# Expert stage of a hybrid decoder layer: the down biases' products moved ahead of the first expert, their transfers behind the first weights

### What does this kernel compute?

```python
def _moe(h, w_router, b_router, w_gate, b_gate, w_up, b_up, w_down, b_down):
    logits = (h @ w_router + b_router).astype(jnp.float32)
    top_val, top_idx = lax.top_k(logits, TOP_K)
    top_w = jax.nn.softmax(top_val, axis=-1)
    ...
    def expert(args):
        xi, e = args
        gate = jnp.minimum(xi @ w_gate[e] + b_gate[e], SWIGLU_LIMIT)
        up = jnp.clip(xi @ w_up[e] + b_up[e], -SWIGLU_LIMIT, SWIGLU_LIMIT)
        return ((up + 1.0) * gate * jax.nn.sigmoid(SWIGLU_ALPHA * gate)) @ w_down[e] + b_down[e]

    y = lax.map(expert, (xb, blk_e)).reshape(n_blk * bm, dm)
    return jax.ops.segment_sum(y[dest] * w_s[:, None], tok_s, num_segments=n_tok)
```

### What was edited?

SyncE asks for expert 1's gate and up weights first and for the bias tables behind them. The products of the down biases leave turn 0 and stand ahead of it, before the gate and up biases of turn 0, in banks 4, 5, 2 and 3, with VectorE's adds ahead of its loop. `ysb` and `comb` are set to zero by GpSimd, so that turn 0 runs `combine` like every other turn; the waits on the semaphores that this raises count one more.

```diff
@@ sync
+            for name in ("gate", "up"):
+                for h in range(2):
+                    load_half(sp, name, 1, h, name + "1")
             sp.dma_start(bdn[:, :], i["b_down"][0]).then_inc(S["bdn_in"], 16)
             for n, name in enumerate(("gate", "up")):
                 sp.dma_start(bgu[NEXP * n:NEXP * n + NEXP, :], i["b_" + name][0]).then_inc(S["bgu_in"], 16)
-            for name in ("gate", "up"):
-                for h in range(2):
-                    load_half(sp, name, 1, h, name + "1")
@@ gpsimd
             nc.gpsimd.iota(rowi, [[2, NROW]], 0, 0).then_inc(S["rowi"], 1)
+            nc.gpsimd.memset(ysb[:, :], 0.0).then_inc(S["down_evac"], 1)
+            nc.gpsimd.memset(comb[:, :], 0.0).then_inc(S["comb_set"], 1)
             gather(0)
@@ tensor (EARLY = [(4, 5), (2, 3), (4, 5)])
             last.then_inc(S["weT_full"], 1)
+            pe.wait_ge(S["weT"], 1)
+            pe.wait_ge(S["bdn_in"], 16)
+            for t in range(3):
+                if t == 2:
+                    pe.wait_ge(S["bd0_added"], 1)
+                for a in range(2):
+                    last = mm(bank[EARLY[t][a]][0:ROWS_T[t], :], weT[:, P * t:P * t + ROWS_T[t]], bdn[:, 512 * a:512 * a + 512],
+                              start=True, stop=True)
+                last.then_inc(S["bd_full"], 1)
             pe.wait_ge(S["bgu_in"], 32)
             biases(0)
 
-            def expert(turn, loads, extra="", rows=combine):
+            def expert(turn, loads, extra=""):
...
-                if rows is combine:
-                    pe.wait_ge(S["down_evac"], turn)
-                    pe.wait_ge(S["comb_set"], turn)
-                    pe.wait_ge(S["added2"], turn)
-                rows(0, (4, 5)).then_inc(S["comb0"], 1)
+                pe.wait_ge(S["down_evac"], turn + 1)
+                pe.wait_ge(S["comb_set"], turn + 1)
+                pe.wait_ge(S["added2"], turn + 1)
+                combine(0, (4, 5)).then_inc(S["comb0"], 1)
...
-            pe.wait_ge(S["weT"], 1)
-            pe.wait_ge(S["bdn_in"], 16)
-            expert(0, 1, "", down_biases)
+            expert(0, 1)
@@ vector
             onehot(1, 1)
+            for t in range(3):
+                dve.wait_ge(S["bd_full"], t + 1)
+                add(t, EARLY[t]).then_inc(S["added2" if t == 2 else f"bd{t}_added"], 1)
             dve.wait_ge(S["rowf"], 1)
```

More of the change, by code:

```diff
@@ L1564, in build @@
     rowi = sig[:, :].bitcast(I32)[:, 0:NROW]
+    EARLY = [(4, 5), (2, 3), (4, 5)]
     LATE = [(4, 5), (2, 6), (3, 7)]
@@ L1666, in combine @@
                 return last
[L1668 to L1673, removed]
             lists(0, 0)
@@ L1697, in expert @@
                 pe.wait_ge(S["added0"], turn + 1)
-                rows(1, (4, 5)).then_inc(S["comb1"], 1)
+                combine(1, (4, 5)).then_inc(S["comb1"], 1)
                 product(turn, loads, "up", 1, xT, "up" + extra)
@@ L1701, in expert @@
                 pe.sem_inc(S["added1_seen"], 1)
-                rows(2, (4, 5)).then_inc(S["comb2"], 1)
+                combine(2, (4, 5)).then_inc(S["comb2"], 1)
                 pe.wait_ge(S["h_act"], turn + 1)
@@ L1717, in _ @@
                 expert(turn, turn)
-            pe.wait_ge(S["down_evac"], n)
-            pe.wait_ge(S["comb_set"], n)
-            pe.wait_ge(S["added2"], n)
+            pe.wait_ge(S["down_evac"], n + 1)
+            pe.wait_ge(S["comb_set"], n + 1)
+            pe.wait_ge(S["added2"], n + 1)
             pe.wait_ge(S["lcol"], n + 1)
@@ L1812, in _ @@
                 ts(comb[:, :], rowf[:, :], lcol[:, 0:1], lcol[:, 1:2], ALU.is_equal, ALU.mult).then_inc(S["comb_set"], 1)
-                dve.wait_ge(S["comb_set"], turn + 1)
+                dve.wait_ge(S["comb_set"], turn + 2)
                 columns()
```

### Where does the old version spend its time?

One profiled execution on the slowest core, in us unless ns is written; L12 is line 12 of the kernel. 1 busy time (PEld: TensorE's weight loads), 2 busy tenths in 40 slices (PEclk: granted clock), 3 DMA queues, 4 the chain that ended last, 5 costly groups with the idle time before them and its releaser, 6 DMA issues.

```text
span 1582.8 us, 17359 instructions
## 1 busy us (share of the span) xinstructions
PE 1424.2 (90%) x6556; PEld 660.1 (42%) x6556; DVE 545.0 (34%) x1096; ACT 166.5 (11%) x366; POOL 154.3 (10%) x131
## 2 busy tenths in 40 slices
PE   5999597889997995999999999899899899999897
PEld 5656476875452644333333332233232232233232
DVE  2137845833233224232332322322323222222233
ACT  1133122112101000000000000000000000000000
POOL 1024444500012000000000000000000000000000
PEclk7999798985568995999999999999999999999999
DMA  7534563010038827869999999999999999999997
GB/s 232 184 121 160 174 242 132 8 47 1 0 114 265 316 99 309 362 263 429 429 429 428 428 429 428 429 429 428 429 429 429 429 428 429 429 427 429 429 428 293
DMA packets 72777, 487.61 MB, mean 308 GB/s; under 512 B 11039, under 2 KB 15647, under 8 KB 48158
## 3 DMA queue, kind: packets, MB, share of 16 engines
q1 hardware_dynamic: 57430, 449.81, 69.1%
q10 hardware_dynamic: 10032, 20.02, 3.6%
q0 software_dynamic: 5280, 17.31, 3.1%
HBM read 481.24 MB, written 5.97 MB: 308 GB/s over the span
## 4 chain that ended last, share of the span: by engine, by line
DMA 40%; PE 20%; DVE 1%; issue 0%; ACT 0%; DVEq 0%; POOLq 0%; ACTq 0%
DMA wu<-in_w_up 40%; PE bank L1655 16%; PE bank L1665 1%; DMA xg<-h_dram,idx 1%; PE bank L1646 1%; PE bank L1671 0%; PE bank L1705 0%; PE bank L1687 0%; PE bank L1637 0%; DVE u L1808 0%; DVE u L1805 0%; DVE xr L1765 0%; DVE oh L1746 0%; ACT ysb L1735 0%; DVEq L1571 0%
## 5 line engine op out<-in xcount | busy, mean ns | idle before, releaser
L1655 PE MATMUL bank<-wu,xT 128*64 128x512 f32 x992 | 225.0, 598 | 47.2 <-DMA wu<-in_w_up 47.2
L1655 PE MATMUL bank<-wd,hT 128*64 128x512 f32 x1024 | 228.5, 599 | 0.0
L1655 PE MATMUL bank<-wg,xT 128*64 128x512 f32 x992 | 222.1, 601 | 0.0
L478 PE MATMUL bank<-hT,wg 128*128 128x280 f32 x640 | 161.2, 412 | 0.1
L1655 PEld LDWEIGHTS bank<-wu,xT 128*64 128x64 f32 x992 | 66.3, 136 | 203.7 <-issue 115.2
L478 PEld LDWEIGHTS bank<-hT,wg 128*128 128x128 f32 x640 | 125.2, 197 | 34.6 <-issue 3.5
L1765 DVE TENSOR_TENSOR xr<-xr,bank 128x512 f32<-128x512 f32 (+1 forms) x198 | 126.3, 679 | 28.2 <-PE bank L1665 24.6
L1655 PEld LDWEIGHTS bank<-wd,hT 128*64 128x64 f32 x1024 | 71.1, 137 | 155.2 <-issue 122.4
L1655 PEld LDWEIGHTS bank<-wg,xT 128*64 128x64 f32 x992 | 67.9, 138 | 151.2 <-issue 136.9
L1614 POOL DMA_INDIRECT xg<-h_dram,idx x33 | 31.5, 956 | 903.0 <-DVE idx L1754 903.0
L1665 PE MATMUL bank<-ysb,comb 64*128 64x512 f32 (+1 forms) x384 | 112.0, 627 | 0.8 <-ACT ysb L1735 0.8
(11 more groups left out here) (411 smaller groups left out, 1338.1 us busy)
## 6 DMA issues: line engine op xcount, KB each, us to landing
wd<-in_w_down SPq DMA_DIRECT2D x64, 2048.0 KB, 25.7
wu<-in_w_up SPq DMA_DIRECT2D x62, 2048.0 KB, 26.2
wg<-in_w_gate SPq DMA_DIRECT2D x62, 2048.0 KB, 24.6
wg<-in_w_in ACTq DMA_DIRECT2D x9, 2048.0 KB, 9.1
wd<-in_cache_k SPq DMA_DIRECT2D x64, 256.0 KB, 3.3
wd<-in_cache_v SPq DMA_DIRECT2D x32, 256.0 KB, 4.5
wd<-in_cache_v POOLq DMA_DIRECT2D x32, 256.0 KB, 3.8
wg<-in_w_in SPq DMA_DIRECT2D x2, 2048.0 KB, 10.3
```

The costliest lines, as they stand in the source:

```text
L478: last = mm(ps(b, P, T), w[:, k, P * c:P * c + P], hT[:, k], start=k == 0, stop=k == 7)
L1655: last = mm(bank[b][64 * a:64 * a + 64, :], x[:, k % 4, 64 * (k // 4):64 * (k // 4) + 64], W[buf][:, k, 512 * a:512 * a + 512], start=name ...
```

### How fast was the old version?

| | before |
|---|---|
| median of 3 runs | 1583.97 us (1581.18 to 1584.38) |
| the profiled execution | 1584.38 us, its span 1582.8 us |
| busy: TensorE | 1424.2 us, 90% |
| busy: VectorE, ScalarE, GpSimd | 545.0, 166.5, 154.3 us |
| DMA | 487.61 MB, mean 308 GB/s |
| chain that ended last | DMA 40%, TensorE 20% of the span |

### What happened to the run time?

The edit cost 1.5% of the run time.

| | before | after |
|---|---|---|
| median, 4 runs each | 1582.58 us (1578.67 to 1584.38) | 1608.38 us (1605.81 to 1609.75) |
| ratio, 95% interval | | 1.0153, 1.0135 to 1.0172 |
| profiled execution and its span | 1584.38, 1582.8 us | 1607.82, 1606.2 us |
| start of the block in the trace | 612.47 us | 616.63 us |
| span from that start to the end | 970.3 us | 989.6 us |

The changed kernel is slower by 25.8 us in the medians. In the two traces the changed block is 19.2 us longer (989.6 - 970.3); the block starts 4.2 us later, behind code that is the same in both.

A forecast was written before the change was run, and what follows sets the result against it. The expert stage was taken to end on the weight stream, following TensorE's delay one for one. First gate product +19 us, less 2.4 and 2.4 given back, made about +14 us: 1597.5 us, range 1592 to 1603.

The forecast's parts named there:

- terms of the forecast's sum: Expert stage: first gate product +19 us, full-clock gate product -2.4, shorter zero combines -2.4, sum about +14 us.
- The main cause: SyncE's in-order queue: bias transfers behind 8 MB land at about 634.5 us instead of some 3 us after issue; TensorE waits.
- One for one to the end: Expert stage: TensorE delay before expert 1's down product's first half delays the end equally; gap-free transfers from about 687 us.
- The step that failed: SyncE's queue: the up pair, issued at 614.99, lands near 635 us, the biases with it at about 634.5.
- From the landing to the first gate product: TensorE, expert 0: six bias products 11.3 us, remaining biases, transposes, list and first combine 4 us; gate product near 650.
- What is given back: Expert 0: gate product at full clock (-2.4 us) and shorter zero combines (-2.4 us), set against the +19 us.
- This product was to run at the full clock: TensorE, expert 0's first gate product: 7.09 us instead of 9.49, -2.4 us.
- The three combines of zeros: Zero combines using two row groups at once: about 0.8 us shorter each than the bias products, -2.4 us together.

### Why was the prediction right in its mechanism and too low in its time?

The forecast was 1597.5 us with a range of 1592 to 1603, 13.5 us above the 1583.97 then known; the kernel took 1608.38 against 1582.58, 25.8 us more. Of the 12.3 us by which the forecast was short, 5.7 lie in the changed block, which grew by 19.2 us, and are traced to terms of the forecast's sum below; 6.6 lie outside it, and their cause stays open.

**The main cause, as forecast.** The tables of biases (three, of 128 KB each; the forecast speaks of two transfers) stand behind 8 MB of weights on one queue, land 25.3 us after the start of the block, and TensorE, which needs them before anything of the first expert, waits 22.3 us. With the tables put first again and all else of the change kept, the kernel took 1584.99 us, a ratio of 0.9999 (0.9982 to 1.0015) to the kernel before: the whole loss is gone. With only the order changed in the kernel before it took 1598.30 us (1.0072). With the tables on ScalarE's queue beside the same weights they landed in 5.3 to 10.5 us, and the kernel took 1585.60. The Trainium skill (DMA: Bandwidth & Descriptors, "Queues, rings and completion order") says that a DMA engine takes a queue's descriptors in ring order and goes round between the queues that have work for it; the landings of 21.8 to 23.0 us on the one queue and 5.3 to 10.5 on the other agree.

**One for one to the end, as forecast.** The weights stream without a gap only from the point where TensorE reaches the down product of expert 1. Up to there the traffic falls to 12, 0 and 0 GB/s in the three slices of 4 us from 672 us on in the kernel before (the forecast took all three for zero), and to 8, 0 and 0 from 696 us on in the changed one. Counted from the start of the block this product starts at 69.50 us before and at 88.96 in the change, 19.5 us later, and the block is 19.2 us longer. In these two and six variants of them it starts at 67.6 to 89.3 us, and from there to the end each takes 900.2 to 901.4 us. With the tables behind 4 MB instead of 8 they landed 9.95 us earlier, the block became 10.3 us shorter, and the kernel took 1592.20 us.

**The step that failed: the landing was put 3.3 us too early.** The forecast had the tables land at 634.5 us, 22.0 from the start of the block; they came at 25.3. It took the 19.8 us from issue to landing that the DMA table gives for the up weights as the landing of both halves. It is the median of two: in the trace of the kernel before the last half lands 22.1 us after its issue at 615.8, at about 637.9.

**From the landing to the first gate product the forecast was short too.** It had 15.3 us and the trace 16.5 (658.41 - 641.92). The bias products took 10.7 instead of 11.3, but the gate and up biases, transposes, list and first combine behind them 5.8 instead of 4, all at a granted clock of 0.50. So the first gate product starts 23.6 us late instead of 19.

**What is given back was put a little too high, and its terms were wrong.** This product was to run at the full clock, 2.4 us shorter; it took 8.19 instead of 9.49, 1.3 shorter, since the granted clock was still 0.50 up to 660 us. The three combines of zeros were to give 2.4 us; the first had already been counted in the 15.3, and the other two, 1.13 and 1.06 us against 1.98 and 1.91, gave 1.1 up to expert 0's transposes. Not foreseen: the first down product ran in 7.09 instead of 8.78 us, 1.7 shorter; in the kernel before the granted clock fell to 0.50 inside it (654 to 656 us), in the changed one it was 1.00 throughout. That is 4.1 us given back instead of 4.8, and the block grew by 19.2 us where the forecast had 14. That the two sizes came no further apart is in part luck, as the down product made up for most of what the other two terms lacked.

**The clock.** The bias products ran at 0.50, 1.2 GHz, for 9.87 us. With 24 extra products that kept TensorE busy up to the landing they took 5.58 us, the block was 4.5 us shorter and the kernel took 1599.27 us: so much of the loss goes with the low clock during them. With 16 such products, which ended 6.5 us before the landing, nothing was won in the block.

**What stays open.** The medians differ by 25.8 us and the blocks by 19.2. In the profiled execution of the changed kernel the block starts 4.2 us later, behind unchanged code: the loads of the cached values, a stretch of 236.90 us in the trace of the kernel before, took 242.13 us in it and 236.9 to 237.3 us in the traces of the six variants. A row of the changed kernel's timeline of SyncE's queue shows it:

```profile
255.38 242.13 SPq L762 DMA_DIRECT2D wd<-in_cache_v  x32
```

From 465 to 500 us the granted clock was 0.76 in that execution and 0.85 before. This stretch is not the only part that varies: in the six variants the block starts anywhere from 610.87 to 615.80 us. Nor do the four executions behind each median settle it: over all 21 recorded of the changed kernel the median is 1606.97 us (1601.58 to 1610.40). The kernel with 16 extra products, whose block is as long as the change's (989.8 us), took 21.3 us more than the kernel before on its chip. So about 20 us are the change's, by the traces; whether the remaining 2 to 7 us are the spread of the executions ahead of the block or something that the changed program brings about there was not settled.

### What carries over to other kernels?

A small table that an in-order engine needs early belongs ahead of large loads on its queue, or on another queue: here 0.4 MB behind 8 MB cost about 20 us, in a stage whose end follows that engine one for one until the stream of weights has become continuous. Work moved ahead to fill a wait must have its operands by then; with the tables first the same move of the products neither gained nor lost (0.9999). And when several transfers share a row of the DMA table, the landing that counts is the last one's, not the median.

### What did the runs show of the hardware that was not expected?

The granted clock stayed at 0.50 from 644 to 660 us in the changed kernel although TensorE was busy for all 16.00 of those microseconds, beginning with the bias products of 32 rows. In the variant with 24 extra products of 128 rows straight ahead of them the clock was 1.00 from 620 to 642 us and fell to 0.50 by 643, with no pause of TensorE but 0.18 us ahead of the bias products. In the kernel before it was 1.00 from 636 to 652 us and 0.50 from 654 to 656, in a stretch where TensorE never paused. What in these products lets the clock fall, no run tells. The Trainium skill (TensorE: Matmul & The Clock Gate, "What's actually happening") says that the gate passes 1.2 or 2.4 GHz by how busy TensorE has recently been. The two levels are seen here, but a busy share of 100%, as the profile counts it, went with the lower one, and the measurement decides.
